# Feed-forward weights of the first tile: loaded onto the chip by GpSimd's converting queue, with their bf16 copies made one tile later

## The edit

The 19 feed-forward units of the first tile no longer go through `wbf`. `load_direct` on GpSimd's queue reads them as float32 from a new input `wplain` (the same weights, without the gap in the middle of a row) and writes bf16 into the `wA` ring; it waits for the unit three places earlier. Its 19 issues stand ahead of the first tile's residual additions (one), among them after the fifth (one), behind them (one), and in `ffn` (sixteen). SyncE's queue skips those units, and TensorE waits for a semaphore of their own. The 19 conversions to `wbf`, which the other three tiles still load, move into the second tile: eight with its first merge additions, four with the last merge additions, seven at the top of its `ffn`. The other conversions keep their order.

```diff
+DIRECT_TILES = (0,)
@@ weight_uses
+        if j in DIRECT_TILES:
+            direct += range(len(uses), len(uses) + len(UP_UNITS + DOWN_UNITS))
         uses += UP_UNITS + DOWN_UNITS
-    return uses
+    return uses, direct
@@ build
+    wplain = din("wplain", [NU - UIDX["up0"], 128, UCAP])
...
+    ring_uses = [i for i, nm in enumerate(wuses) if nm not in SMALL]
+    direct_at = {}
+    for i in direct:
+        r = ring_uses.index(i)
+        direct_at[i] = (r, 16 * (1 + sum(1 for k in direct_at if direct_at[k][0] % 3 == r % 3)))
@@ pe_prog, weights
-            pe.wait_ge((s_wB if ring == "B" else s_wA)[r % 3], 16 * (r // 3 + 1))
+            if i in direct:
+                pe.wait_ge(s_wD[r % 3], direct_at[i][1])
+            else:
+                earlier = sum(1 for k in direct if ring == "A" and k < i and direct_at[k][0] % 3 == r % 3)
+                pe.wait_ge((s_wB if ring == "B" else s_wA)[r % 3], 16 * (r // 3 + 1 - earlier))
@@ pool_prog, first_pooling
-                if i in (0, 2):
+                if i == 0:
                     cast_weights(1)
@@ add_resid
                 po_.tensor_tensor(out=x[:, ot, 0:n], in0=x[:, ot, 0:n], in1=tf[:, u % 3, 0:n], op=ALU.add).then_inc(s_x2, 1)
+                if which == "out" and t["j"] in DIRECT_TILES and ot == 4:
+                    load_direct()
@@ back
-            if j == 0:
-                for ot in (1, 3, 5, 7):
-                    full_wait(po_, ("b", j, 2, ot))
-                    cast_weights(1)
             for ot in range(8):
...
-                if j == 0 and ot in (1, 5):
+                if j == 1:
                     cast_weights(1)
                 po_.tensor_tensor(out=m2T[:, ot, 0:n], ...).then_inc(s_ma, 1)
...
-                if j == 0 and ot in (1, 5):
+                if j == 1 and ot >= 4:
                     cast_weights(1)
                 po_.tensor_tensor(out=mgT[:, ot, 0:n], ...).then_inc(s_mg, 1)
+            if j in DIRECT_TILES:
+                load_direct()
             add_resid(t, "out")
             if j + 1 < NM:
                 pool_edges(mains[j + 1])
+            if j in DIRECT_TILES:
+                load_direct()
@@ ffn
-            for q in range(10):
-                if j == 0:
-                    full_wait(po_, ("gt", 0, 2 * q))
+            for q in range(11):
+                if j in DIRECT_TILES:
+                    load_direct()
+                if j == 1 and q < 7:
                     cast_weights(1)
...
+            if j in DIRECT_TILES:
+                for ot in range(5):
+                    load_direct()
@@ new in pool_prog
+        def load_direct():
+            i = direct[n_direct[0]]
+            n_direct[0] += 1
+            r = direct_at[i][0]
+            ui = UIDX[wuses[i]]
+            tot = unit_cols(wuses[i])
+            full_wait(po_, unit_done[ring_uses[r - 3]])
+            po_.dma_start(out=wA[r % 3][:, 0:tot], in_=wplain[ui - UIDX["up0"], :, 0:tot]).then_inc(s_wD[r % 3], 16)
@@ sp_prog, load_weights
+                if i in direct:
+                    rings[ring].append(i)
+                    nxt["w"] += 1
+                    nxt[ring] += 1
+                    continue
                 sp.wait_ge(s_cv[ui], 16)
```

More of the change, by code:

```diff
@@ L127, in weight_uses @@
     uses = ["in0", "in1"]
+    direct = []
     for j in range(nmain):
@@ L340, in build @@
     hflag = cst[:, 288:289]
-    wuses = weight_uses(NM)
+    wuses, direct = weight_uses(NM)
+    ring_uses = [i for i, nm in enumerate(wuses) if nm not in SMALL]
[3 more added lines that the diff above has]
+        direct_at[i] = (r, 16 * (1 + sum(1 for k in direct_at if direct_at[k][0] % 3 == r % 3)))
     unit_done = {}
@@ L347, in build @@
     s_wA = [sem(f"wldA{i}") for i in range(3)]
+    s_wD = [sem(f"wdirect{i}") for i in range(3)]
     s_wB = [sem(f"wldB{i}") for i in range(3)]
@@ L2309, in cast_weights @@
                               in_=wsrc[ui, :, :, 0:tot // NPC]).then_inc(s_cv[ui], 16)
+        def load_direct():
[6 more added lines that the diff above has]
+            po_.dma_start(out=wA[r % 3][:, 0:tot], in_=wplain[ui - UIDX["up0"], :, 0:tot]).then_inc(s_wD[r % 3], 16)
+        n_direct = [0]
         n_cast = [0]
@@ L2486, in prep_inputs @@
     wsrc = np.stack([unit_host(u, W) for u in UNITS])
+    wplain = np.zeros((NU - UIDX["up0"], 128, UCAP), f32)
+    for i in range(UIDX["up0"], NU):
+        tot = unit_cols(UNITS[i][0])
+        wplain[i - UIDX["up0"], :, 0:tot] = wsrc[i, :, :, 0:tot // NPC].reshape(128, tot)
     wp = g("w_pool")
@@ L2551, in prep_inputs @@
             "ch": np.stack([sconv[s].T.reshape(NFF, 128, HC).transpose(1, 0, 2) for s in ss], axis=2),
-            "wsrc": wsrc, "wpool": wpool, "prm": prm, "s5p": s5p, "cst": cst.astype(f32),
+            "wsrc": wsrc, "wplain": wplain, "wpool": wpool, "prm": prm, "s5p": s5p, "cst": cst.astype(f32),
         }
```

## The computation

```python
h = rmsnorm(x, g_pre1)
z = h @ w_in                      # split: S5 input 512 | pooling input 256 | memory queries 256
gates = sigmoid(h @ w_gate + b_gate)              # 3 branches x 1024
merged = sum(gates[b] * (branch_b(z) @ w_br_b) for b in (ssm, pool, mem))
x = x + rmsnorm(merged @ w_out, g_post1)
h2 = rmsnorm(x, g_pre2)
a, g = split(h2 @ w_ffn_up, 2)    # 1024 -> 2 x 2816
act = gelu(causal_conv3(a) + b_dw) * g
x = x + rmsnorm(act @ w_ffn_down, g_post2)        # 2816 -> 1024
```

## Where the time went without the edit

| | |
|---|---|
| time, median of 3 runs | 1425.25 us (1423.87 to 1429.66) |
| profiled execution: its own time / span of its slowest core (core 1) | 1425.84 us / 1424.3 us |
| spans of the eight cores | 1411.4 to 1424.3 us |
| PE / PEld / DVE / ACT / POOL busy | 86% / 67% / 57% / 39% / 26% of the span |
| chain that ended last, by engine | PE 51%, DVE 22%, issue 10%, ACT 7%, DMA 4%, POOL 4% |
| HBM read / written | 223.56 MB / 39.65 MB |

### One profiled run, no edit

The page is one execution under the profiler, slowest core; times in us unless marked ns, Lnnn a source line. Parts: engine busy times, 40 slices in busy tenths (PEclk is TensorE's granted clock), DMA queues, the critical chain, the costliest instruction groups (busy, mean ns, idle before and its releaser), DMA issues.

```text
span 1424.3 us, 29271 instructions; the slowest of 8 cores (1411.4 to 1424.3 us)
## 1 busy us (share of the span) xinstructions
PE 1220.7 (86%) x10368; PEld 957.0 (67%) x10368; DVE 808.7 (57%) x1612; ACT 559.5 (39%) x1201; POOL 367.8 (26%) x472
## 2 busy tenths in 40 slices
PE   1989968858898888999988999999879999959992
PEld 0566645646686766878767777787667777838882
DVE  6776686385235766533557787234676852157713
ACT  3644434332354334424532343344434533343331
POOL 0669650373223100024310002243000022330003
PEclk9999978888898999989979999999899999969997
DMA  9795976669999999552314325532232353304331
GB/s 185 133 131 94 130 116 162 113 109 174 156 180 158 191 183 167 189 195 105 119 60 141 109 103 184 195 104 90 92 117 103 105 181 136 134 30 149 130 123 65
DMA packets 39774, 190.12 MB, mean 133 GB/s; under 512 B 9040, under 2 KB 9936, under 8 KB 25936
## 3 DMA queue, kind: packets, MB, share of 16 engines
q1 hardware_dynamic: 25984, 143.68, 31.0%
q0 software_dynamic: 13648, 44.57, 24.2%
HBM read 223.56 MB, written 39.65 MB: 185 GB/s over the span
## 4 chain that ended last, share of the span: by engine, by line
PE 51%; DVE 22%; issue 10%; ACT 7%; DMA 4%; POOL 4%; DVEq 1%; ACTq 0%; POOLq 0%; SPq 0%
PE ps L554 34%; DVE s_arena L2051 5%; DVE s_arena L2054 4%; DVE s_arena L2048 3%; DMA s_wA<-wbf 2%; PE ps L599 2%; ACT s_arena L1381 2%; PE ps L885 2%; DVE s_arena L1901 2%; PE ps L621 2%; DMA s_arena<-wsrc 2%; PE ps L568 2%; DVE s_arena L2027 2%; PE ps L883 1%; PE ps L784 1%
## 5 line engine op out<-in xcount | busy, mean ns | idle before, releaser
L554 PE MATMUL ps<-s_arena,s_wA 128*128 128x260 bf16 (+1 forms) x6656 | 811.0, 280 | 60.7 <-DVE s_arena L2027 30.7
L554 PEld LDWEIGHTS ps<-s_arena,s_wA 128*128 128x128 bf16 x6656 | 651.0, 99 | 193.2 <-issue 83.5
L2250 POOL TENSOR_TENSOR s_arena<-s_arena 128x520 f32<-128x520 f32 (+1 forms) x64 | 97.7, 1550 | 499.5 <-DVE s_arena L1938 499.5
L1947 DVE SCALAR_TENSOR_TENSOR s_arena<-s_arena,ps 128x520 f32<-128x520 f32 (+1 forms) x96 | 66.8, 697 | 179.9 <-PE ps L554 78.4
L1938 DVE SCALAR_TENSOR_TENSOR s_arena<-s_arena,s_prm,s_rstd 128x520 f32<-128x520 f32 (+1 forms) x64 | 84.6, 1362 | 130.1 <-ACT s_rstd L1129 130.1
L1381 ACT ACTIVATE s_arena<-s_arena 128x520 bf16<-128x520 f32 (+1 forms) x88 | 55.7, 632 | 240.3 <-DVE s_arena L2054 240.3
L1279 ACT ACTIVATE s_arena<-ps,s_hbias 128x520 f32<-128x520 f32 (+1 forms) x96 | 66.6, 697 | 157.7 <-PE ps L554 157.7
L2027 DVE TENSOR_TENSOR s_arena<-ps,s_arena 128x520 bf16<-128x520 f32 (+1 forms) x88 | 61.7, 702 | 80.6 <-ACT s_arena L1381 58.8
L1106 ACT ACTIVATE s_sq<-s_arena 128x520 bf16<-128x520 f32 (+1 forms) x120 | 75.4, 636 | 20.9 <-POOL s_arena L2250 12.7
L2051 DVE SCALAR_TENSOR_TENSOR s_arena<-s_arena,s_prm 128x520 f32<-128x520 f32 (+1 forms) x88 | 72.1, 819 | 9.6 <-DVE s_arena L2048 0.5
L599 PE MATMUL ps<-s_arena,s_wA 128*128 128x512 bf16 x192 | 48.3, 400 | 29.5 <-ACT s_arena L1444 28.9
(11 more groups left out here) (244 smaller groups left out, 1603.8 us busy)
## 6 DMA issues: line engine op xcount, KB each, us to landing
s_wA<-wbf SPq DMA_DIRECT2D x84, 1024.0 KB, 5.6
s_wA<-wbf SPq DMA_DIRECT2D x32, 704.0 KB, 4.1
wbf<-wsrc POOLq DMA_DIRECT2D x21, 1024.0 KB, 26.4
s_wA<-xpre POOLq DMA_DIRECT2D x12, 1024.0 KB, 12.1
s_wB<-wbf SPq DMA_DIRECT2D x20, 512.0 KB, 7.1
s_arena<-xT SPq DMA_DIRECT2D x3, 2080.0 KB, 10.8
yT<-s_arena SPq DMA_DIRECT2D x3, 2080.0 KB, 7.5
wbf<-wsrc POOLq DMA_DIRECT2D x8, 704.0 KB, 38.5
```

The costliest lines, as they stand in the source:

```text
L554: ins = pe.matmul(ap[:, hf, 0:hn], lh, rh[:, hf * hn:(hf + 1) * hn], start=kc == 0, stop=kc == kcn - 1)
L2250: po_.tensor_tensor(out=x[:, ot, 0:n], in0=x[:, ot, 0:n], in1=tf[:, u % 3, 0:n], op=ALU.add).then_inc(s_x2, 1)
```

## On the chip

Run time went up by 1.2%.

| | before | after |
|---|---|---|
| time, median | 1425.87 us (1423.87 to 1429.66, 4 runs) | 1441.91 us (1439.61 to 1449.48, 4 runs) |
| ratio | | 1.012, 95% interval [1.0091, 1.0148] |
| spans of the eight cores in the profiled execution | 1411.4 to 1424.3 us | 1432.4 to 1447.9 us |

The change made the kernel 1.2% slower. In some executions the cores of one die show a lower granted clock than the others and the time is some per cent longer; ratios and their intervals here leave such executions out, medians hold all. The page after (slowest core, core 6): the busy slices, the queues, and two rows of the DMA issues.

What follows compares the result with a forecast made beforehand. TensorE, with VectorE beside it, was taken to set the pace in the first tile's feed-forward, the full DMA engines costing almost nothing. Sum: 1425.3 - 3 + 0.7 + 4 = 1427 us, range 1417 to 1441.

Steps and rivals of the forecast that it cites:

- The first tile keeps up on direct loads: First tile's feed-forward: a direct up-unit load costs about 8 us of the engines against 8 to 9 us between units.
- The issue among the residual additions: First tile's residual additions: one direct-load issue placed among them was claimed to add 0.7 us.
- 3 of the 6.9 us of weight waits in the first tile are won: First tile's feed-forward: of TensorE's 6.9 us in four waits for weight loads, 3 us were claimed as won.
- The engines are full until about 850 us: Second tile: 19 conversions, 16.6 MB or about 128 us, beside its own loads, about 80 us, fill 637 to about 850 us.
- That costs the second tile 4 us: Second tile: with the engines filled by conversions and its own loads, short waits were expected, 4 us in all.
- The last down units may come short: End of the second tile's feed-forward: engines full just where the last down units need their copies; short waits, 4 us.

## Review

### Why the prediction was wrong

The prediction was 1427 us, no change, with a range up to 1441; the measured time is 1441.91 us, 1.2% slower.

The main cause of the outcome is the 19 conversions from float32 to bf16 in DRAM, which the change put beside the second tile's own loads. With them left out, and everything else of the change kept, the kernel took 0.9998 [0.9975, 1.002] of the time before. With them the 16 DMA engines are full from 640 to about 870 us, and in that time the smaller weight loads (512 and 704 KB) take 14 to 17 us to land instead of 4, those of 1024 KB from 640 to 665 us 23 instead of 7 (core 0); TensorE's waits for weights rose from 3.5 to 18.0 us on the mean of the cores.

1. *The first tile keeps up on direct loads.* Right. They landed in 7.9 us (9.6 on core 0) where 12.1 had been assumed, and TensorE never waited for one. The issue among the residual additions, put at 0.7 us, took 0.53 us of GpSimd, and the stretch that holds it, from the first tile's S5 outputs into the second tile's `front`, took 81.0 us instead of 80.4.
2. *3 of the 6.9 us of weight waits in the first tile are won.* Wrong, in a small way. The 6.9 us stood on one core; the mean of the eight was 3.5. These waits did vanish, but the first tile's stretch is 172.6 us beside 173.0: in it TensorE's waits for VectorE rose from 9.6 to 12.8 us on the mean of the cores, so what was not waited for weights was waited for the vector work.
3. *The engines are full until about 850 us.* Right as a mechanism, 20 us short. The 19 conversions are 17.3 MB and not 16.6, and cost 8.3 us for one MB and not 7.7: 143 us instead of 128. With some 80 us of the tile's own traffic, by the shares of before from 640 to 880 us on core 0 (0.29, 0.29, 0.30, 0.35, 0.29, 0.49 of 40 us each), they make 223 us. The engines were full until about 870 us, and the last conversion landed at 875.
4. *That costs the second tile 4 us.* This is the step that failed: it cost 18.6 us. It was sized on the first tile, which had full engines and lost next to nothing by it. That reading of the kernel before is right: from the first up column to the S5 rows the first tile took 158.5 us and the second 159.9 on the mean of the cores. But two things differ there. In the first tile the 19 conversions were issued over 215 us and landed in 46 us (median, core 0); in the second within 125 us, landing in 101.4. And the order of the units: a load is safe by the time between the freeing of its ring place and its use, and the second half of the S5 branch weights has 11.5 us in the second tile, where the memory branch's weights (`brm`) hold its place to the end of the last gate ahead of it; in the first tile its place was that of a unit used up before the GLU and a whole gate. In the second tile the load took 16.9 us to land. It cost 4.8 us of waiting on the mean of the cores, and behind it the multiplications were 1.3 us slower on core 0; 1.1 us more were waited for the last merge additions, behind GpSimd's issues. The stretch grew by 7.8 us. In a kernel whose second tile reads copies made long before, it took 81.6 us, and 76.7 with eight of the conversions issued some 75 us later besides.
5. *The last down units may come short.* Right as a place, far too small: the up stage with the first down unit grew by 1.9 us and the rest by 8.9. TensorE waited 5.1 and 8.0 us for weights there (mean of the cores), in the up stage in part in place of VectorE, for which it waited 2.9 us less. Their copies landed late (SyncE's queue stood 68.2 us for copies on core 0), but with the second tile's feed-forward loads reading copies made long before, these stretches gave back only 4.0 of the 10.8 us: the loads themselves then took 15.0 us, against about 12 that a ring of three allows here.

How much of the down stage belongs to late copies and how much to slow loads is not split further by these runs, as each hides the other. That the pile of conversions is behind both is shown: with eight of them put back into the first tile and eleven left in the second, the kernel took 1.0023 [0.9996, 1.005] of the time before, and the waits for weights fell to 0.5 us.

The Trainium skill, on the page "DMA: Bandwidth & Descriptors", section "Queues, rings and completion order", says that each engine takes turns between the queues that have work for it, packet by packet. The trace agrees: on core 0 from 640 to 680 us queue 0 had 732 packets and 56.3% of the engines' time and queue 1 634 packets and 43.6%, while the 512 KB load on queue 1 took 16.9 us to land instead of 4.0.

### What to carry to other kernels

Before traffic is moved to a stage with idle DMA engines, ask of every load there whether it has time in hand: compare the time from the freeing of its buffer to its use with the landing time on full engines, not with the mean DMA share. That another stage bore full engines proved little here, as its order of units, its rate of issue and so its landing times differed. Here it paid to spread the traffic: with eleven of the 19 conversions beside the second tile and eight beside the first the kernel lost 0.2% (interval from nothing to 0.5%), with all 19 beside the second 1.2%.

### What the runs showed of the hardware

- A conversion of float32 to bf16 from DRAM to DRAM cost 8.3 us of all 16 engines for one MB written: leaving 17.3 MB of them out of the changed kernel took its queue 0 from 445 to 302 us on core 0. The same bytes put straight on the chip cost less: between the kernel before (0.245 x 1411.4 = 346 us of queue 0, core 0) and the changed one without these conversions (302 us) 17.3 MB changed from the one kind to the other, which is 2.5 us less for one MB, so by this estimate 5.8 us.
- A direct load of 1024 KB landed in 7.9 us on the slowest core and 9.6 us on core 0 (medians), at a DMA share of 0.66 and 0.67 from 446 to 600 us.
- Behind a wait of 5.62 us TensorE's next 16 multiplications took 3.29 us instead of 1.95 (core 0). The granted clock was 0.57 from 671.5 to 674.8 us, near the lower of its two levels, and 1.00 from 674.7 to 680 us; over 640 to 680 us it was 0.96, beside 1.00 in the kernel before. The Trainium skill's page "TensorE: Matmul & The Clock Gate", section "Part 1: The HAM clock gate", gives the two levels, 1.2 GHz for an idle and 2.4 GHz for a busy engine; the trace agrees with the direction. This wait thus cost more than its own length.
